# Second feed-forward layer: the opening's weight sums, weight low parts and two token low parts made by GpSimd instead of VectorE

### What is the reference?

```python
def swiglu(x, wg, wu, wd):
    return (jax.nn.silu(x @ wg) * (x @ wu)) @ wd
...
y = layer_norm(ALPHA * h + 0.5 * swiglu(h, w_ffn_gate[1], w_ffn_up[1], w_ffn_down[1]), ln_g[2], ln_b[2])
```

### What does the change do?

In the second layer's opening GpSimd makes the four sums of the first weight tile and its seven low parts, in one sequence, without the wait for the stored tokens that stands ahead of VectorE's part; then, when the second token set's low part q = 0 is there, that set's low parts q = 1 and q = 4. VectorE keeps the token sums and the other token low parts, in the order that they had. The first layer and the loop are as they were.

```diff
                 if own is None:
                     pool.sem_inc(low, SEVEN)
+                else:
+                    pool.wait_ge(g.raw_ok[0], again + 16)
+                    for i in range(4):
+                        if i in (1, 2):
+                            pool.wait_ge(summed, i)
+                        left_sum(g, nc.gpsimd, g.fs, 0, i).then_inc(summed, 1)
+                        first_fill(i)
+                    for q in range(4, SEVEN):
+                        first_fill(q)
+                    for q in (1, 4):
+                        pool.wait_ge(other.low_b, 1)
+                        other.low(pool, nc.gpsimd, q)
...
+                def first_fill(q):
+                    pool.wait_ge(high, q + 1)
+                    nc.gpsimd.tensor_tensor(w_lo[:, q], left_factor(g, g.fs, 0, q), w_hi[:, q].bitcast(F32), ALU.subtract)\
+                        .then_inc(low, 1)
...
                         other.third(dve, nc.vector)
-                        for q in (1, 4, 5):
+                        for q in (1, 4, 5) if own is None else (5,):
                             other.low(dve, nc.vector, q)
...
-                    first_parts(("S", 0), ("w", 0), ("x", 0), ("T", 0), ("S", 1), ("w", 1), ("x", 1), ("T", 1), ("S", 2),
-                                ("x", 4), ("w", 2), ("x", 2), ("T", 2), ("S", 3), ("w", 3), ("x", 3), ("T", 3), ("w", 4),
-                                ("x", 5), ("w", 5), ("x", 6), ("w", 6))
+                    first_parts(("x", 0), ("T", 0), ("x", 1), ("T", 1), ("x", 4), ("x", 2), ("T", 2), ("x", 3), ("T", 3),
+                                ("x", 5), ("x", 6))
```

More of the change, by code:

```diff
@@ L937, in first_parts @@
                     for kind, x in steps:
[L938 to L944, removed]
+                        if kind == "x":
                             own.remainder(dve, x)
```

### Where does the old version spend its time?

How to read it: one execution, slowest core, us unless ns; L and a number is a source line. 1 busy time by engine, 2 the same in 40 slices (tenths; PEclk the granted TensorE clock), 3 DMA queues, 4 the chain that set the end, 5 groups by cost and what they waited for, 6 DMA issues and landing times. The chain is left out here.

```text
span 3368.6 us, 60147 instructions
## 1 busy us (share of the span) xinstructions
PE 3104.4 (92%) x22058; PEld 2821.8 (84%) x22058; DVE 1256.2 (37%) x2337; ACT 973.6 (29%) x1945; POOL 1064.9 (32%) x1083
## 2 busy tenths in 40 slices
PE   7999998998798899778999999999895999998997
PEld 6999998997797898555888766666695999998997
DVE  6433333324307232555121033333445333333335
ACT  5333332001201111345100044444245333332002
POOL 0444443333120121022211144545271444442331
PEclk8999999999898999899999999999797999999998
DMA  6222224221102212210211199999432222215212
GB/s 226 77 76 76 76 83 145 84 70 32 38 25 63 54 44 67 84 56 23 61 51 47 55 311 311 324 305 322 153 105 85 84 74 74 74 63 175 98 57 78
DMA packets 289045, 362.66 MB, mean 108 GB/s; under 512 B 19232, under 2 KB 204012, under 8 KB 287604
## 3 DMA queue, kind: packets, MB, share of 16 engines
q1 hardware_dynamic: 264148, 284.99, 26.3%
q0 software_dynamic: 24736, 75.52, 6.4%
HBM read 314.24 MB, written 46.20 MB: 107 GB/s over the span
## 5 line engine op out<-in xcount | busy, mean ns | idle before, releaser
L801 PE MATMUL u_b<-xc_hi_f,u_w_hi 128*128 128x272 f32 x2464 | 717.0, 291 | 36.4 <-DVE br L900 15.3
L801 PE MATMUL u_b<-xc_hi_f,u_w_lo 128*128 128x272 f32 x2464 | 715.2, 290 | 0.0
L801 PE MATMUL u_b<-xc_lo_f,u_w_hi 128*128 128x272 f32 x2464 | 711.5, 289 | 0.0
L801 PEld LDWEIGHTS u_b<-xc_hi_f,u_w_hi 128*128 128x128 f32 x2464 | 465.9, 189 | 38.0 <-issue 38.0
L801 PEld LDWEIGHTS u_b<-xc_lo_f,u_w_hi 128*128 128x128 f32 x2464 | 466.8, 189 | 0.0
L801 PEld LDWEIGHTS u_b<-xc_hi_f,u_w_lo 128*128 128x128 f32 x2464 | 465.7, 189 | 0.0
L770 POOL TENSOR_TENSOR u_w_lo<-br,u_w_hi 128x512 fp32r<-128x512 f32 x231 | 298.5, 1318 | 336.1 <-ACT u_w_hi L822 336.1
L900 DVE TENSOR_TENSOR br<-br,u_b 128x272 f32<-128x272 f32 x440 | 184.4, 436 | 552.3 <-PE u_b L801 545.4
L834 ACT COPY br<-u_b 128x272 f32<-128x272 f32 x352 | 126.3, 385 | 424.5 <-PE u_b L801 423.3
L1082 DVE SCALAR_TENSOR_TENSOR br<-f_acc,br 128x1092 f32 x80 | 103.6, 1294 | 324.9 <-PE f_acc L214 324.9
L2951 POOL DMA_DIRECT2D br<-cache_fox_v x256 | 138.4, 541 | 222.9 <-PE d_ov L3033 193.4
(11 more groups left out here) (448 smaller groups left out, 6361.0 us busy)
## 6 DMA issues: line engine op xcount, KB each, us to landing
br<-cache_fox_k SPq DMA_DIRECT2D x256, 256.0 KB, 6.1
br<-cache_fox_v POOLq DMA_DIRECT2D x256, 256.0 KB, 5.6
hid_d<-br SPq DMA_DIRECT2D x44, 544.0 KB, 3.2
mem<-w_ffn_down SPq DMA_DIRECT2D x80, 256.0 KB, 2.9
mem<-w_out SPq DMA_DIRECT2D x24, 512.0 KB, 4.2
mem<-w_ffn_gate SPq DMA_DIRECT2D x11, 1024.0 KB, 5.6
br<-w_ffn_up SPq DMA_DIRECT2D x11, 1024.0 KB, 5.5
br<-w_ffn_gate SPq DMA_DIRECT2D x11, 1024.0 KB, 5.7
```

The costliest lines, as they stand in the source:

```text
L801: mm = nc.tensor.matmul(dst, wt[:, q, k, :], src[:, q, k, :], start=(k == 0 and x == 0 and q not in (3, 6)), stop=(k == H - 1 and x == 2), ...
```

### How long did it take before?

| what | value |
|---|---|
| time, median of 3 runs | 3367.57 us (3366.6 to 3377.01) |
| profiled execution: its own time, its span | 3371.16 us, 3368.6 us |
| TensorE busy | 3104.4 us, 92% |
| VectorE busy | 1256.2 us, 37% |
| ScalarE busy | 973.6 us, 29% |
| GpSimd busy | 1064.9 us, 32% |

### What was predicted before the run?

TensorE's fourth block product, waiting for VectorE in the second layer's opening, was taken to set the kernel's end: about 5 us later, less about one from the later remainders, +4 us, giving 3371.5 us, range 3365 to 3377.

### What happened to the run time?

New time over old: 1.0021, so close to no change.

The kernel became slower: 3377.89 us (median of 12 runs) where the kernel before takes 3369.57 (12 runs). The ratio is 1.0021, 95% interval 1.0012 to 1.003, which is 4 to 10 us.

A forecast was written before the change was run, and what follows sets the result against it.

The forecast's parts named there:

- The step that GpSimd's work would exclude VectorE's: Second layer's opening: both engines on SBUF nearly exclude one another, so work done around 2580 us ends around 2585.
- the case that the engines overlap: Second layer's opening: engines overlap well, VectorE ends 3.7 us earlier, later remainders save 2 more, giving 3362 us.
- the two later remainders: Two 128x1088 remainders leave VectorE for GpSimd, about 5.4 us there; claimed to give back about one us.
- +4 us: Whole kernel: TensorE's fourth product begins about 5 us later, the two later remainders give back about one.
- the step that a later opening moves the kernel's end by as much: From its fourth block product in the second layer's opening TensorE hardly stops, so the kernel's end moves with that start.

### Why was the prediction right, and what it mis-sized?

**The main cause.** In this opening GpSimd and VectorE hardly work side by side: where both have two inputs in SBUF they take turns, operation by operation. In the changed kernel VectorE's token operations of 128x1088 took about 2.3 us each where they took 1.29, and GpSimd's 128x512 operations 2.33 where they take 1.27 alone. Two of the eleven weight operations moved ran ahead of VectorE's work; the nine beside it stretched VectorE's operations by 8.60 us, almost one us each, while on VectorE itself those nine had taken 5.54 (from start to start). So VectorE's first result of the stage came 4.9 us later after the stage's start, which is ScalarE's table load (31.43 for 26.53 us), and TensorE, which waits for it, began its next product 4.9 us later too. The Trainium skill states in "SBUF — State Buffer", section "Who interferes with whom", that a VectorE instruction with two SBUF inputs contends with a GpSimd instruction that reads SBUF, and that the one that comes second is blocked, not slowed in proportion. The trace agrees in the main: one operation of each engine takes 2.3 us together, where the two alone take 1.29 and 1.27.

**The step that GpSimd's work would exclude VectorE's was right.** The prediction read it from one product that took 2.37 instead of 1.29 us beside GpSimd, added 12 us of GpSimd to 13.5 of VectorE, and put the end of this work about 5 us later (its own sum, 25.5 us from 2560.2, gives 5.6); the first result came 4.9 later. That it is so close is in part luck, because two sizes in the sum were off and made up for one another. From VectorE's first token operation to the end of its work on the first weight tile and token set the traces have 24.68 us for 19.85. The token operations were stretched by 8.60, not by the whole 12 us of GpSimd's work; the nine weight operations that had stood between them are gone, -5.54; and VectorE waited 2.33 us for ScalarE's casts instead of 0.56, +1.77, which the sum did not have. A run in which nothing was moved, and GpSimd only subtracted SBUF data that no engine waits for, put the first result 9.0 us later and made the kernel 1.0035 times as long (interval 1.0022 to 1.0047). That is the contention by itself; it is more than 4.9 because VectorE there still does the weight operations as well.

**Another explanation, longer hand-overs between more engines or GpSimd's slower pace in the chain, fell.** With every hand-over kept and GpSimd's weight operations cut to an eighth of their columns, VectorE's operations were back at about 1.3 us and the first result came at 23.71 us, 2.8 earlier than before the change. That is near the gain that the prediction gave for the case that the engines overlap (3 us in one place, 3.7 in another). As for the pace: in the changed kernel VectorE never waits for GpSimd in its opening, and GpSimd is done with the weights 8.6 us before VectorE's first result.

**The step that the two later remainders (the second token set's low parts q = 1 and q = 4) would give back about 1 us was wrong in sign.** The prediction credited VectorE with two operations less at that place, and did not charge in full those that remain there. With only these two low parts moved to GpSimd the opening became 1.13 us longer: GpSimd took 6.07 us over them (forecast 5.4), and the two VectorE operations beside it took 3.48 and 3.51 us instead of 1.28 and 1.29. The time from VectorE's first result to its second grew by 3.6 us, the two operations fewer afterwards gave back 2.4.

**The sum.** +4 us was forecast; the traces show +6.0 in the opening, up to ScalarE's first cast of the next weight tile (4.9 from the weights, 1.1 from the token low parts), and the two parts run alone give just these two numbers. The kernel's median rose by 8.3 us, and the interval of 4 to 10 holds 6.0 and just reaches down to the 4 forecast. From the base that the prediction started from, 3367.57 us, the ratio of 1.0021 gives 3374.6, inside its 3365 to 3377; the new median itself, 3377.89, stands beside a base of 3369.57 and lies just above. What the other 2 us are, if they are real, is not settled. The pair of traces cannot say: the changed kernel's span is 10.5 us longer, 6.66 of it from stages ahead of the change, 6.03 from the opening, and -2.19 from what follows. The start of the stage varied between 2557 and 2564 us among the six profiled executions (this pair, the three runs above and one with the weight part alone), and what follows the opening took 768.7 to 771.2 us in them, in no order with the opening's length. So the traces don't contradict the step that a later opening moves the kernel's end by as much, but they show it only to within some 2.5 us.

### What carries over to other kernels?

Before elementwise work with two SBUF inputs goes from VectorE to GpSimd, look in the trace for a place where both already run such work: if VectorE's operation is there stretched by as much as GpSimd overlaps it, the moved work still occupies VectorE, at GpSimd's slower pace. Here GpSimd's work held up nearly every VectorE operation with two SBUF inputs that it met, so lay such a move where VectorE is idle. A bystander run, in which the helping engine does the same amount of work that nobody waits for, shows contention apart from a longer chain; one in which the helper's operations are cut short and all hand-overs stay shows the hand-overs apart from contention.

### What was not expected of the hardware?

With both engines busy the turns go one operation to one, and the engine with the shorter operation loses most in proportion: with its weight operations cut to 128x64, GpSimd's 0.32 us became 1.37 beside VectorE, which itself stayed at 1.29 to 1.41. The turns overlap a little: the pair took 2.3 us where the two alone take 1.29 and 1.27. A VectorE operation with one input in PSUM is not touched: the result at 2614.44 us in the changed kernel took 0.44 us in the middle of GpSimd's low parts (2613.89 to 2618.60), and its kind takes 0.42 to 0.44 with GpSimd idle. The section "Who interferes with whom" of the Trainium skill's "SBUF — State Buffer" says so: VectorE instructions with at most one SBUF input do not contend with GpSimd outside VectorE's two-port modes. The trace agrees, by that 0.44.
